# First 512 tokens loaded, normed and turned before the modulation; the scan's keys weighted by ScalarE

## The edit

In the opening block the four tiles of tokens 0 to 511 are loaded first, then two blocks of `w_ada`, the first projection's weights, the other two blocks of `w_ada`, and last the five other tiles. The norm runs in four batches of tiles (0 to 3, 4 and 5, 6 and 7, 8), all norming on VectorE. Tiles 0 to 3 are turned unmodulated and then modulated in place by halves of the channels, as the halves of the modulation come. The three units of the first projection over tokens 0 to 511 move into the opening block, each as two half contractions; they go to banks 4, 5 and 7. The other five tiles are turned between them, and their modulation is applied as they leave PSUM. The units of the first projection are ordered by token span, and the later blocks of `w_ada` come after every third unit from unit 9 on instead of every fourth from unit 3. In the scan ScalarE weights the keys, head by head, two steps ahead; GpSimd has no work there. The squares of a finished tile are one ScalarE instruction over 384 columns, and VectorE sums them.

```diff
+FIRST_TILES = BANK // P
+BATCHES = ((0, FIRST_TILES), (FIRST_TILES, FIRST_TILES + 2), (FIRST_TILES + 2, NT - 1), (NT - 1, NT))
+HALF = KD // 2
...
-SPANS = ((slice(0, LAT), 0), (slice(LAT, TOK), 1))
+U_BANKS = 6
+
+def unit_bank(i):
+
+    return (4, 5, 7)[i] if i < FIRST_UNITS else (i - FIRST_UNITS) % U_BANKS
...
+def part_bank(n):
+
+    return 4 + n if n < 2 else n - 2
...
+        def tokens(t):
+            sp.dma_start(x_res[:, t, :], x_all[t * P:(t + 1) * P, :]).then_inc(x_loaded[t], 16)
+
+        def modulation(n):
             b = BLOCKS[n]
             sp.dma_start(early[n], ada_src[:, :, b * BANK:(b + 1) * BANK]).then_inc(ada_loaded[n], 16)
+
+        for t in range(FIRST_TILES):
+            tokens(t)
+        modulation(0)
+        modulation(1)
         sp.dma_start(w_first, w_in.rearrange("(k p) n -> p k n", p=P)[:, :, C_QA:C_QA + AW]).then_inc(w_first_in, 16)
+        modulation(2)
+        modulation(3)
+        for t in range(FIRST_TILES, NT):
+            tokens(t)
...
-        for t in range(NT):
-            act.wait_ge(x_loaded[t // 3], 48)
-            if t:
-                st.settle()
-            st.add(nc.scalar.activation(sq_junk, x_res[:, t, :], ACT.Square, accum_out=ss[:, t:t + 1]))
-        st.settle()
-        nc.scalar.activation(sq_junk[:, 0:1], ss[:, 0:1], ACT.Square).then_inc(squares, 1)
-        act.wait_ge(mean_ready, 1)
-        nc.scalar.activation(y0, ss, ACT.Sqrt).then_inc(guess_ready, 1)
-
-        def scaled_x(t):
-            nc.scalar.activation(x_res[:, t, :], x_res[:, t, :], ACT.Copy, scale=y0[:, t:t + 1]).then_inc(xn_act, 1)
-
-        act.wait_ge(r_ready, 1)
...
-        for t in range(NT):
+
+        def evacuate(t):
+            act.wait_ge(x_turned1, t + 1)
+            for k in range(4):
+                ins = nc.scalar.activation(hT[:, k, t * P:(t + 1) * P], bank(2 * (t % 2))[:, k * P:(k + 1) * P], ACT.Identity,
+                                           scale=modc[:, 1, k, side(t):side(t) + 1], bias=modc[:, 0, k, side(t):side(t) + 1])
+            ins.then_inc(ht_act, 1)
+
+        def squares_of(n):
+            for t in range(*BATCHES[n]):
+                act.wait_ge(x_loaded[t], 16)
+                if t:
+                    act.wait_ge(squares, t)
+                nc.scalar.activation(sq_junk, x_res[:, t, :], ACT.Square, accum_out=ss[:, t:t + 1]).then_inc(squares, 1)
...
+        def root_of(n):
+            c = slice(*BATCHES[n])
+            act.wait_ge(mean_ready, n + 1)
+            nc.scalar.activation(y0[:, c], ss[:, c], ACT.Sqrt).then_inc(guess_ready, 1)
+
+        def modulate(half):
+            act.wait_ge(mod_ready, 2 * half + 2)
+            act.wait_ge(ht_dve if half else ht_act, FIRST_TILES)
+            for k in range(HALF * half + 2, HALF * half + HALF):
+                ins = nc.scalar.activation(hT[:, k, 0:BANK], hT[:, k, 0:BANK], ACT.Identity, scale=modc[:, 1, k, 0:1], bias=modc[:, 0, k, 0:1])
+            ins.then_inc(first_act, 1)
...
+        squares_of(0)
+        root_of(0)
+        for t in range(FIRST_TILES):
             act.wait_ge(x_turned1, t + 1)
...
-            if t % 2 == 0 and t + 3 < NT:
-                scaled_x(t + 3)
-        act.wait_ge(ht_act, NT)
-        act.wait_ge(ht_dve, NT)
-        for k in (0, 1, 4, 5):
-            act.wait_ge(mod_ready, 2 if k < 4 else 4)
-            for cols_n, v in SPANS:
-                nc.scalar.activation(hT[:, k, cols_n], hT[:, k, cols_n], ACT.Identity, scale=modc[:, 1, k, v:v + 1], bias=modc[:, 0, k, v:v + 1])
+        modulate(0)
+        modulate(1)
+        squares_of(1)
+        root_of(1)
+        squares_of(2)
+        evacuate(FIRST_TILES)
+        root_of(2)
+        evacuate(FIRST_TILES + 1)
+        squares_of(3)
+        root_of(3)
+        for t in range(FIRST_TILES + 2, NT):
+            evacuate(t)
...
-        def scale_h(k):
-            for cols_n, v in SPANS:
-                nc.vector.tensor_scalar(hT[:, k, cols_n], hT[:, k, cols_n], modc[:, 1, k, v:v + 1], modc[:, 0, k, v:v + 1], ALU.mult, ALU.add)
-
-        scaled_x(0)
-        scaled_x(2)
...
+        def evacuate(t):
             dve.wait_ge(x_turned1, t + 1)
...
-            if t % 2 == 0 and t + 4 < NT:
-                scaled_x(t + 4)
-            if t % 3 == 2:
-                parts(t // 3)
-                columns(t // 3)
-        dve.wait_ge(ht_act, NT)
-        dve.wait_ge(ht_dve, NT)
-        dve.wait_ge(mod_ready, 2)
-        scale_h(2)
-        scale_h(3)
-        parts(3)
-        columns(3)
-        dve.wait_ge(mod_ready, 4)
-        scale_h(6)
-        scale_h(7)
+            for k in range(4, KD):
+                ins = nc.vector.tensor_scalar(hT[:, k, t * P:(t + 1) * P], bank(2 * (t % 2) + 1)[:, (k - 4) * P:(k - 3) * P],
+                                              modc[:, 1, k, side(t):side(t) + 1], modc[:, 0, k, side(t):side(t) + 1], ALU.mult, ALU.add)
+            ins.then_inc(ht_dve, 1)
+
+        def batch(n):
+            c = slice(*BATCHES[n])
+            dve.wait_ge(squares, c.stop)
+            nc.vector.tensor_scalar(ss[:, c], ss[:, c], 1.0 / D, EPS, ALU.mult, ALU.add).then_inc(mean_ready, 1)
+            dve.wait_ge(guess_ready, n + 1)
+            newton(st, y0[:, c], nt1[:, c], ss[:, c])
+            for t in range(*BATCHES[n]):
+                nc.vector.tensor_scalar(x_res[:, t, :], x_res[:, t, :], y0[:, t:t + 1], None, ALU.mult).then_inc(xn_dve, 1)
+
+        def modulate(half):
+            dve.wait_ge(ht_dve if half else ht_act, FIRST_TILES)
+            dve.wait_ge(mod_ready, 2 * half + 2)
+            for k in range(HALF * half, HALF * half + 2):
+                ins = nc.vector.tensor_scalar(hT[:, k, 0:BANK], hT[:, k, 0:BANK], modc[:, 1, k, 0:1], modc[:, 0, k, 0:1], ALU.mult, ALU.add)
+            ins.then_inc(first_dve, 1)
+
+        batch(0)
+        for t in range(FIRST_TILES):
+            dve.wait_ge(x_turned1, t + 1)
+            nc.vector.tensor_copy(hT[:, 4:KD, t * P:(t + 1) * P], bank(2 * (t % 2) + 1).rearrange("p (k t) -> p k t", k=4)).then_inc(ht_dve, 1)
+        dve.wait_ge(const_ready, 32)
+        st.link(nc.vector.tensor_scalar(bcol[:, 1, :], bcol[:, 1, :], 1.0, None, ALU.add))
+        for half in range(2):
+            for n in (2 * half, 2 * half + 1):
+                parts(n)
+                columns(n)
+            modulate(half)
+        batch(1)
+        batch(2)
+        evacuate(FIRST_TILES)
+        evacuate(FIRST_TILES + 1)
+        batch(3)
+        for t in range(FIRST_TILES + 2, NT):
+            evacuate(t)
...
-        pe.wait_ge(silu_done, 1)
-        for t in range(NT):
-            if t % 2:
-                pe.wait_ge(xn_act, t // 2 + 1)
-            else:
-                pe.wait_ge(xn_dve, t // 2 + 1)
+        def turn(t):
+            pe.wait_ge(xn_dve, t + 1)
...
             last.then_inc(x_turned1, 1)
-            if t % 3 == 2:
-                parts(t // 3)
-                columns(t // 3)
-        parts(3)
-        columns(3)
+
+        def half_unit(b, half):
+            pe.wait_ge(first_act, half + 1)
+            pe.wait_ge(first_dve, half + 1)
+            for k in range(HALF * half, HALF * half + HALF):
+                last = nc.tensor.matmul(bank(unit_bank(b)), w_first[:, k, b * P:(b + 1) * P], hT[:, k, 0:BANK], start=(k == 0), stop=(k == KD - 1))
+            if half:
+                last.then_inc(proj_mm, 1)
+
+        for t in range(FIRST_TILES):
+            turn(t)
+        pe.wait_ge(silu_done, 1)
+        for n in range(2):
+            parts(n)
+            columns(n)
+        pe.wait_ge(w_first_in, 16)
+        half_unit(0, 0)
+        half_unit(1, 0)
+        for n in range(2, EARLY):
+            parts(n)
+            columns(n)
+        half_unit(2, 0)
+        for b in range(FIRST_UNITS):
+            half_unit(b, 1)
+            for t in ((4, 5), (6, 7), (8,))[b]:
+                turn(t)
...
 for g, (kind, c0, n) in enumerate(groups):
-    if kind != "N":
-        for b in range(n // P):
-            units += [(g, b, P, t0, tn) for t0, tn in ((0, 512), (512, 512), (1024, 128))]
+    spans = ((0, 512), (512, 512), (1024, 128))
+    if g == 0:
+        units += [(g, b, P, t0, tn) for t0, tn in spans for b in range(n // P)]
+    elif kind != "N":
+        units += [(g, b, P, t0, tn) for b in range(n // P) for t0, tn in spans]
...
 pm = block_of
 REST = len(BLOCKS) - EARLY
-EVERY = 4
-U_BANKS = 6
+EVERY = 3
+ADA_FROM = 3 * FIRST_UNITS
 
 def parts_after(i):
 
-    n, r = divmod(i - (EVERY - 1), EVERY)
+    n, r = divmod(i - ADA_FROM, EVERY)
...
                     pe.wait_ge(w_first_in, 16)
                 else:
                     pe.wait_ge(w_loaded[g % 2], 16 * ((g + 1) // 2))
-            if i >= U_BANKS:
-                pe.wait_ge(proj_evac, i - U_BANKS + 1)
+            same = [j for j in range(i) if unit_bank(j) == unit_bank(i)]
+            if same:
+                pe.wait_ge(proj_evac, same[-1] + 1)
...
@@ -1052,14 +1124,6 @@
     @block.gpsimd
     def _(pool):
```

(162 more changed lines are left out.)

## What the kernel has to compute

```python
mod = silu(c) @ w_ada + b_ada                      # 1024 x 6144, one row for latent, one for context tokens
sh1, sc1, g1, sh2, sc2, g2 = split(mod, 6)
h = rms_norm(x, norm1) * (1 + sc1) + sh1
proj = h @ w_in + b_in                             # q, k, v of attention; q, k, v, o and gates of the mLSTM; pool
out_a = neighborhood_attention(...)                # 6 heads of 64
hb = mlstm_bidirectional(qb, kb, vb, gates)        # 4 heads of 96, chunks scanned forward and backward
#   per step: kw = k * exp(g - m_new); C = decay * C + kw^T v; h = (w_inter * q C + s v) / den
out_b = sigmoid(ob) * hb * rsqrt(mean(hb * hb) + EPS) * ml_norm
x = x + g1 * (concat(out_a, out_b, pool) @ w_out)
y = x + g2 * moe(rms_norm(x, norm2) * (1 + sc2) + sh2)   # 16 experts, then the final norm
```

## Baseline

| | us |
|---|---|
| median of 3 runs | 1423.59 |
| lowest, highest | 1421.68, 1423.6 |
| the profiled execution: its time, its span | 1420.63, 1418.9 |
| TensorE busy, share of the span | 1278.4, 90% |
| VectorE, ScalarE, GpSimd busy | 506.3, 295.6, 139.5 |
| mean granted clock of TensorE | 0.938 |

### One profiled run, no edit

The page is one execution under the profiler, slowest core; times in us unless marked ns, Lnnn a source line. Parts: engine busy times, 40 slices in busy tenths (PEclk is TensorE's granted clock), DMA queues, the critical chain, the costliest instruction groups (busy, mean ns, idle before and its releaser), DMA issues. The chain is left out here.

```text
span 1418.9 us, 16505 instructions
## 1 busy us (share of the span) xinstructions
PE 1278.4 (90%) x6482; PEld 891.3 (63%) x6482; DVE 506.3 (36%) x1372; ACT 295.6 (21%) x695; POOL 139.5 (10%) x122
## 2 busy tenths in 40 slices
PE   2899999999999999988589998389999999999992
PEld 2445445554577778878545555378778787777781
DVE  2311273111112677679633333721221222222235
ACT  5300000032100455545611112011010000100031
POOL 0100000000002110012000000150212112021101
PEclk9999999999999799968799998589999999999996
DMA  9697231100313130042252221766869588696895
GB/s 331 228 251 196 103 119 45 45 25 20 82 45 53 27 46 2 1 130 71 92 183 74 89 75 60 263 227 205 294 204 303 184 278 297 226 313 227 270 351 192
DMA packets 130827, 220.92 MB, mean 156 GB/s; under 512 B 41189, under 2 KB 60517, under 8 KB 130599
## 3 DMA queue, kind: packets, MB, share of 16 engines
q1 hardware_dynamic: 118059, 187.84, 40.4%
q0 software_dynamic: 9440, 31.92, 8.1%
q10 hardware_dynamic: 3248, 0.08, 0.1%
HBM read 190.43 MB, written 32.48 MB: 157 GB/s over the span
## 5 line engine op out<-in xcount | busy, mean ns | idle before, releaser
L1737 PEld LDWEIGHTS ps<-sb 128*128 128x128 f32 x2048 | 288.2, 190 | 6.0 <-issue 5.4
L1737 PE MATMUL ps<-sb 128*128 128x192 f32 (+2 forms) x2048 | 291.1, 303 | 0.4 <-DVE sb L2134 0.4
L587 PE MATMUL ps<-sb 128*128 128x512 f32 (+1 forms) x576 | 191.1, 492 | 3.7 <-PEq L261 3.7
L590 PE MATMUL ps<-sb 128*128 128x384 f32 (+1 forms) x576 | 175.3, 463 | 0.0
L587 PEld LDWEIGHTS ps<-sb 128*128 128x128 f32 x576 | 94.9, 191 | 102.1 <-issue 99.3
L590 PEld LDWEIGHTS ps<-sb 128*128 128x128 f32 x576 | 107.9, 189 | 67.9 <-DVE sb L661 2.6
L1664 PE MATMUL ps<-sb 128*128 128x512 f32 x288 | 133.8, 620 | 0.0
L1755 PE MATMUL ps<-sb 128*128 128x512 f32 x256 | 112.7, 593 | 2.5 <-DVE sb L2134 2.4
L2131 DVE TENSOR_TENSOR sb<-ps,sb 128x192 f32<-128x192 f32 (+2 forms) x64 | 21.0, 329 | 244.2 <-ACT sb L1874 244.2
L1664 PEld LDWEIGHTS ps<-sb 128*128 128x128 f32 x288 | 56.4, 201 | 65.4 <-issue 65.4
L1755 PEld LDWEIGHTS ps<-sb 128*128 128x128 f32 x256 | 47.6, 190 | 56.5 <-issue 55.9
(11 more groups left out here) (331 smaller groups left out, 1323.4 us busy)
## 6 DMA issues: line engine op xcount, KB each, us to landing
sb<-in_w_gate SPq DMA_DIRECT2D x16, 2048.0 KB, 8.5
sb<-in_w_up SPq DMA_DIRECT2D x16, 2048.0 KB, 14.4
sb<-in_w_down SPq DMA_DIRECT2D x32, 1024.0 KB, 11.2
sb<-in_w_ada SPq DMA_DIRECT2D x12, 2048.0 KB, 18.2
sb<-in_w_in SPq DMA_DIRECT2D x7, 1536.0 KB, 6.5
sb<-in_x_all SPq DMA_DIRECT2D x18, 512.0 KB, 7.4
h_rows<-sb POOLq DMA_DIRECT2D x12, 512.0 KB, 5.2
sb<-r_rows SPq DMA_DIRECT2D x18, 256.0 KB, 3.3
```

The lines of the kernel that those rows point to most:

```text
L587: last = nc.tensor.matmul(bank(i % U_BANKS)[0:m, 0:tn], w[:, k, b * m:(b + 1) * m], hT[:, k, t0:t0 + tn], start=(k == 0), stop=(k == KD - 1))
L590: last = nc.tensor.matmul(bank(i % U_BANKS)[:, 0:m], hT[:, k, t0:t0 + P], w[:, k, 0:m], start=(k == 0), stop=(k == KD - 1))
L1737: last = nc.tensor.matmul(bank(f % 2)[:, n * CAP:n * CAP + cap], gate_w(w_of[odd], n, k, f), xT[:, k, odd * CAP:odd * CAP + cap], start=(k ...
```

## Measured

New time over old: 0.9892, so faster.

The changed kernel took 1406.35 us (median of 4 runs, 1405.7 to 1409.02) against 1422.63 us: ratio 0.9892, 95% interval 0.9873 to 0.9911, so 12.7 to 18.1 us less. The same kernel measured again on another occasion, beside its own runs of the kernel before, took 1410.93 us (5 runs, 1406.92 to 1412.04) against 1421.71 us: ratio 0.9926, 0.9913 to 0.994. The nine runs together have a median of 1409.02 us; the gain is thus about 11 to 16 us, and the profiled execution (1409.02 us, span 1407.4 us) shows 11.5 of it.

What follows compares the result with a forecast made beforehand. TensorE was taken to bound the kernel where the change acts: 20.6 us from units less 13 of opening growth, written as 8, plus 2 for the clock, scan zero, about 10 us faster: 1413 us, range 1406 to 1420 (8 in 10).

Steps and rivals of the forecast that it cites:

- TensorE bounds the stretch behind the opening: First projection: TensorE runs without a pause for 21.07 us from 54.41 us, so time won ahead should reach the end.
- Three units are worth 20.6 us: Opening: three units of 512 tokens move in, each 16 records of 0.43 us, 6.9 us a unit, 20.6 us together.
- the opening grows by 13: Opening: modulation blocks, half units and late tiles form a chain ending near 67 us instead of 54.4, about 13 us later.
- The clock gives 2 us back: Start of the first projections: TensorE, busier beforehand, avoids some 5 us of 0.86 us records; 2 us added to the gain.
- The scan counts as zero: Scan: VectorE is the limit; added sums cost 5.5 us at most, other changes return about as much, so zero net.
- The nine added sums: Scan, VectorE: sums over 384 columns, each at most 0.79 us; seven lie inside the loop, 5.5 us at most.
- GpSimd leaving and the shorter last squares: Scan: these two savings were to give back about as much as the added sums cost, 5.5 us at most.
- The way to the other side: Opening: 48 half-unit records each take 0.43 us more, 21 us against 10 won, so 1434 us; slower by over 0.2%: 0.07.

## Afterwards

### Why the prediction was nearly right, with two terms off

The forecast was 1413 us, 10 us less, of which the opening was to give all and the scan nothing; the whole change measured 1406.35 us on one occasion and 1410.93 us on another, 11 to 16 us less. The 1406.35 us lie at the very edge of the range of 1406 to 1420. The main cause is what the forecast said: TensorE filled its waits in the opening with three units of the first projection, which brought attention forward by 6.9 us. With those units left in the second block and the rest of the change kept, the kernel took 1425.27 us, slower than the 1422.3 us of the kernel before. The second cause, worth 5.0 us, the forecast did not have: GpSimd's key products had been stretching VectorE's instructions in the scan.

- **TensorE bounds the stretch behind the opening, so time won there reaches the end.** Right. Attention started 6.9 us earlier in the profile. With the new opening alone the kernel took 1415.98 us, 6.4 us less.
- **Three units are worth 20.6 us and the opening grows by 13.** The first part held: from the start of the second block to attention took 366.7 us with the units moved out and 387.7 with them left in, 21.0 less, though the clock and a new wait (both below) are in that too. The growth was 14.5 us (54.4 to 68.9 us); the forecast's 20.6 - 13, which it wrote as 8, is 7.6. What ends the opening is the chain that norms, turns and modulates the five late tiles: without the units it still ended at 66.5 us, at a granted clock of 0.75 where it was 0.98 with them. So the units added 2.4 us to the opening, net of the clock that they kept up.
- **The clock gives 2 us back.** Right in kind: the second block now begins at 0.43 us a record instead of 0.86 us, about 2.5 us over six records. The half units lost 1.4 us at their own start (8.50 us for the first pair against 7.11 for the next), which is in the 14.5.
- **Not in the forecast: a new wait on loads.** With less work in the second block ahead of them, the second projection's weights came 1.24 us late for TensorE in the profile; with the new opening alone a later block of `w_ada` came 2.36 us late. The kernel before has no such wait between its second block and attention. So 20.6 - 14.5 + 2.5 - 1.2 = 7.4 us, where 6.9 were measured and 10 had been forecast.
- **The scan counts as zero: this step failed.** It gained 5.0 us (70.1 us for scan and tail against 75.1), and the scan's part of the change alone took the kernel to 1418.77 us, 3.6 us less. The nine added sums were priced well: 0.55 us each, 4.8 us in all. What was set against them (GpSimd leaving and the shorter last squares, "about as much") was too small: the keys' leaving GpSimd took 6.4 us off, and the new squares left VectorE 3.3 us less idle. The forecast took a VectorE instruction's mean of 0.79 us as its cost; 0.68 us, the median, is its cost, and the rest was GpSimd reading SBUF at the same time. With the keys put back on GpSimd, and all else changed, scan and tail took 76.5 us and the kernel 1414.22 us: the keys cost that stage 6.4 us, 4.8 of it in stretched VectorE instructions. The rival, that the new squares brought the gain, falls: with them, and the keys still on GpSimd, the stage is 1.4 us longer than before (76.5 against 75.1).
- **The way to the other side, half units at the low clock for 21 us,** did not happen; 1.4 us was all in this profile, and at most 2.8 in the three others with the units in the opening.

So the sum came out close partly by luck, because two errors offset each other: the opening gave some 3 us less than forecast and the scan 5 us more. The medians of opening alone and scan alone add to 9.9 us, the stages of the profile (6.9 and 5.0) to about 12. The 16 us of the first occasion are more than the traces account for; that part stays open. Stretches whose code was not changed differ by 2.6 to 3.1 us between profiles, which may be part of it, but that is not shown for those runs.

### What to carry to other kernels

Work of a later stage moved into a stage that waits for another engine is paid by what the waiting chain grows, not by its own length (here 2.4 us for 20.6 us of work); measure that chain with the moved work taken out. Before a term is set to zero, compare an instruction's mean with its median: where they differ, another engine may be in the way. What is won at the start of a stage whose weights are loaded just in time can be partly paid back as waits on those loads (here 1.0 to 2.4 us).

### What the runs showed of the hardware

One GpSimd instruction of some 0.9 us that reads SBUF made a VectorE instruction with two SBUF inputs up to twice as long. An instruction of VectorE with one input in PSUM kept its 0.30 us. The minimum, median and maximum (ns) of VectorE's weight product in the scan, before and after:

```profile
L1259 DVE SCALAR_TENSOR_TENSOR sb<-sb x18: 677/684/1324, 627.2 to 689.0; 128x512 f32<-128x512 f32 x18
```

```profile
L1337 DVE SCALAR_TENSOR_TENSOR sb<-sb x18: 679/684/693, 619.1 to 675.8; 128x512 f32<-128x512 f32 x18
```

The median is the same; the maximum of 1324 ns is gone. I had not expected the granted clock to differ with it: over scan and tail it was 0.83 (kernel before) and 0.84 (change with the keys put back) with the keys on GpSimd and 0.91 in the changed kernel (0.95 when it was measured again), with TensorE busy for 48.4 us instead of 53.5 on the same work. What the clock had to do with the keys is not shown.

In the opening the clock differed as well. With the three units left out, and TensorE idle for 36.2 of 66.5 us, it was granted 0.75, and turning the first two late tiles took 3.68 us; with the units in, and idle for 24.4 of 68.9 us, it was 0.98, and the same turn took 1.91 us. The kernel before, idle for 32.9 of 54.4 us, had 0.98 too.
